# Scatters that add in DRAM instead of a sum over four rows at the end (mixer and MoE block, one core)

## The chip, the cores and the metric

The kernel runs on 1 core of one Trainium2 chip. The metric is the device time of one execution in microseconds (us), as a median of runs.

## The reference, cut to what matters

512 tokens of 1024 values pass a mixer sub-layer and then a mixture-of-experts (MoE) sub-layer. Only the latter is touched here:

```
logits = ht @ w_router + b_router                 # 512 tokens, 32 experts
top_val, top_idx = top_k(logits, 4); gate = softmax(top_val)
for each expert e, for its tokens:
    hg  = x @ w_gu[e] + b_gu[e]                   # 1024 -> 2048
    gt  = min(hg[:, :1024], 7); up = clip(hg[:, 1024:], -7, 7)
    act = (up + 1) * gt * sigmoid(1.702 * gt)
    yb  = act @ w_down[e] + b_down[e]             # 1024 -> 1024
y[token] = sum over its 4 experts of gate * yb    # 2048 assignments, 4 per token
x = x + gate2 * rms_norm(y, moe_post_g)
```

All is float32. The weights of the 32 experts are 12 MB each.

## The kernel before, in words

The order of work on each engine is written out by hand, with semaphores between the engines. Up to some 620 us the mixer runs. Then the router: PE, ACT and DVE compute the top 4, sort the experts by their number of tokens and build tables, in which column by column stand the row of a token (`token_of`), the row of an assignment (`asg_of`, 4 x token + k) and the gate (`gate_of`). The columns of the small blocks are turned to row numbers of half rows in `tok_s` and `asg_s` (lines 1169 to 1173).

The experts then run in 16 pairs, `pair(j, nxt)` on every engine: the expert of rank j with up to 128 tokens as the "big block", the expert of rank 31-j with up to 64 tokens as the "small block", whose rows are cut into halves so that it fills 128 partitions. What an expert has beyond its block goes to extra blocks behind the pairs (`over_block`); with these inputs there is one. The weights stream from DRAM in units of 1 MB through eight buffers `craw`; SP issues a unit when its buffer is free (line 348, 349). For a big block each unit is split by ACT (line 666) and DVE (line 1089) into a high and a low part in `csplit`, and PE multiplies in three passes (line 1653, with `xe` the tokens and `ae` the activations). The small block is multiplied without splitting (line 1664).

POOL (GpSimd) moves the rows. For each pair, in this order: gather the next pair's tokens from `h2_rows` in DRAM (`gather_big`, line 1374, into `xg`; `gather_small`, line 1385, into `xgs`), choose biases (lines 1392, 1397), scatter the pair's weighted results into `y_rows` in DRAM (`scatter_big` from `yg`, line 1418; `scatter_small` from `ys`, line 1427), then set the next labels (lines 1402 to 1411), for which it waits until the scatters have landed. `y_rows` has a row for each of the 2048 assignments, so that each is written once. Behind the pairs POOL runs a loop of 16 turns, of which as many do an extra block as there are, and then tells SP that all is there (`moe_done`).

At the end SP reads `y_rows` in eight DMAs of 1 MB into `yt` (line 461), DVE adds the four rows of each token (lines 1282, 1284), ACT squares and takes the root (lines 788, 790), DVE scales and adds to x2 (lines 1275, 1277), for four tiles of 128 tokens, and SP stores each tile (line 464).

Of the kernel before, what the change touches and what calls it, by code (L numbers as in the profile page):

```python
# [25 lines left out]
P = 128  # L26
# [42 lines left out]
def build(nc, x, cond, ada_w, ada_b, mix_pre_g, mix_post_g, w_in, sc_conv, sc_out, cf_conv, cf_conv_b,  # L69
          cf_ln_g, cf_ln_b, cf_out, cf_out_b, pool_w, pool_scale, w_o, moe_pre_g, moe_post_g,  # L70
          w_router, b_router, w_gu, b_gu, w_down, b_down, out):
    with ExitStack() as ctx:
# [86 lines left out]
        csplit4 = at("csplit4", o_s + 16 * KB, [P, SPL, 2, 2 * D], F32R)  # L159
        csplit = [csplit4[:, (u + 1) % SPL] for u in range(SPL)]  # L160
        scrap2 = at("scrap2", o_2, [P, D])
        yt = at("yt", o_ht, [P, TT, TOP_K, D])
        yg = at("yg", o_misc + 1408 + 1536, [P, D])
        as_ = at("as_", o_misc + 1408 + 1536 + 4 * KB, [P, 4, 2, SMALL])
        o = o_misc + 1408 + 1536
# [46 lines left out]
        eye_b = at("eye_b", o, [P, EXPERTS, 2]); o += 256  # L212
        key = at("key", o, [P, EXPERTS]); o += 128
        dg = at("dg", o, [P, 6, EXPERTS]); o += 768
        asg_s = at("asg_s", o, [P, PAIRS], I32); o += 64
        tok_s = at("tok_s", o, [P, PAIRS], I32); o += 64
        gate_s = at("gate_s", o, [P, PAIRS]); o += 64
        order = at("order", o, [1, EXPERTS], I32); o += 128
# [8 lines left out]
        tok_s_now = at("tok_s_now", o, [P, 1], I32); o += 32  # L227
        asg_s_now = at("asg_s_now", o, [P, 1], I32); o += 32
        gate_s_now = at("gate_s_now", o, [P, 1]); o += 32
        fence = at("fence", o, [P, 5]); o += 32  # L230
        assert o <= o_misc + 1408
        before = at("before", o_2 + 20 * KB + 1024, [P, TT + 1, EXPERTS])
        lT = at("lT", o_2 + 20 * KB, [P, 2, P])
# [3 lines left out]
        gate_of = at("gate_of", o_misc + 14592, [P, P])  # L237
        hots = at("hots", o_2 + 24 * KB, [P, 4, 4, P])
        h2_rows = nc.dram_tensor("h2_rows", (T, D), F32).ap()
        y_rows = nc.dram_tensor("y_rows", (T * TOP_K, D), F32).ap()  # L240
        h2_halves = h2_rows.rearrange("t (h n) -> (t h) n", h=2)
        y_halves = y_rows.rearrange("t (h n) -> (t h) n", h=2)

# [34 lines left out]
            sem("mark_done"), sem("rank_mm"), sem("codes_ready"))  # L278
        logit_read, router_mm, lT_done = sem("logit_read"), sem("router_mm"), sem("lT_done")
        consts2, hots_done, table_mm, tokens_ready = sem("consts2"), sem("hots_done"), sem("table_mm"), sem("tokens_ready")  # L280
        bst_full, bias_hi, bias_ready, route_step, place_mm = (
            sem("bst_full"), sem("bias_hi"), sem("bias_ready"), sem("route_step"), sem("place_mm"))
        unit_full = [sem(f"unit_full{u}") for u in range(RAW)]
        c_hi = sem("c_hi")
        c_lo = sem("c_lo")
# [12 lines left out]
        yt_full = ada1_full  # L298
        stored = x_full
        x2_full = x_full  # L300
        sum_step, sqz_done, stat3, sd3_done, out_ready = (
            sem("sum_step"), sem("sqz_done"), sem("stat3"), sem("sd3_done"), sem("out_ready"))


        def w_in_block(col, i):
# [11 lines left out]
        def _(sp):  # L317
# [138 lines left out]
                    over_loads(j, sp.value_load(order[0:1, ds(code_j // 4, 1)], min_val=0, max_val=EXPERTS - 1))  # L456
            sp.wait_ge(moe_done, 1)
            for t in range(TT):
                of_tile = y_rows[t * P * TOP_K:(t + 1) * P * TOP_K, :].rearrange("(p k) n -> p k n", k=TOP_K)
                for h in range(2):  # L460
                    sp.dma_start(yt[:, t, 2 * h:2 * h + 2, :], of_tile[:, 2 * h:2 * h + 2, :]).then_inc(yt_full[2 * t + h], 16)
            for t in range(TT):
                sp.wait_ge(out_ready, 2 * t + 2)
                sp.dma_start(out[0, t * P:(t + 1) * P, :], x2[:, t, :]).then_inc(stored, 16)
# [4 lines left out]
        def _(act):  # L469
# [313 lines left out]
                    over_block(j)  # L783

            for t in range(TT):
                act.wait_ge(sum_step, 3 * t + 3)
                act.wait_ge(sqz_done, t)
                act.activation(scrap2[:, :], yt[:, t, 0, :], ACT.Square, accum_out=st2[:, 0, t:t + 1]).then_inc(sqz_done, 1)
                act.wait_ge(stat3, 2 * t + 1)
                act.activation(st2[:, 2, t:t + 1], st2[:, 1, t:t + 1], ACT.Sqrt).then_inc(sd3_done, 1)  # L790
# [3 lines left out]
        def _(dve):  # L794
# [374 lines left out]
            for h in range(2):  # L1169
                to = slice(h * SMALL, (h + 1) * SMALL)  # L1170
                dve.tensor_scalar(tok_s[to, :], token_of[small_rows, small_cols], 2.0, float(h), ALU.mult, ALU.add).then_inc(tokens_ready, 1)
                dve.tensor_scalar(asg_s[to, :], asg_of[small_rows, small_cols], 2.0, float(h), ALU.mult, ALU.add).then_inc(tokens_ready, 1)
                dve.tensor_copy(gate_s[to, :], gate_of[small_rows, small_cols]).then_inc(tokens_ready, 1)
            dve.memset(eye_b[:, :, :], 0.0).then_inc(tokens_ready, 1)
            dve.wait_ge(tokens_ready, 9)
            for g in range(4):
                to = slice(g * EXPERTS, (g + 1) * EXPERTS)
                dve.tensor_copy(eye_b[to, :, g % 2], is_at[to, :]).then_inc(tokens_ready, 1)
# [90 lines left out]
            def last_norm(t):  # L1269
                dve.wait_ge(sqz_done, t + 1)  # L1270
                dve.tensor_scalar(st2[:, 1, t:t + 1], st2[:, 0, t:t + 1], 1.0 / D, NORM_EPS, ALU.mult, ALU.add).then_inc(stat3, 1)
                dve.wait_ge(sd3_done, t + 1)
                dve.reciprocal(st2[:, 3, t:t + 1], st2[:, 2, t:t + 1]).then_inc(stat3, 1)
                dve.wait_ge(stat3, 2 * t + 2)
                dve.scalar_tensor_tensor(yt[:, t, 1, :], yt[:, t, 0, :], st2[:, 3, t:t + 1], rows[:, 3, :], ALU.mult, ALU.mult).then_inc(out_ready, 1)
                dve.wait_ge(out_ready, 2 * t + 1)
                dve.tensor_tensor(x2[:, t, :], x2[:, t, :], yt[:, t, 1, :], ALU.add).then_inc(out_ready, 1)

            for t in range(TT):
                for h in range(2):  # L1280
                    dve.wait_ge(yt_full[2 * t + h], 32)
                    dve.tensor_tensor(yt[:, t, 2 * h, :], yt[:, t, 2 * h, :], yt[:, t, 2 * h + 1, :], ALU.add).then_inc(sum_step, 1)
                dve.wait_ge(sum_step, 3 * t + 2)
                dve.tensor_tensor(yt[:, t, 0, :], yt[:, t, 0, :], yt[:, t, 2, :], ALU.add).then_inc(sum_step, 1)
                if t >= 1:
                    last_norm(t - 1)
            last_norm(TT - 1)


        @block.gpsimd  # L1290
        def _(pool):
# [69 lines left out]
            pool.memset(xg[:, :], 0.0).then_inc(consts2, 1)  # L1361
            pool.memset(xgs[:, :], 0.0).then_inc(consts2, 1)
            pool.wait_ge(consts2, 19)
            last_token, last_row = pool.to_reg(T - 1), pool.to_reg(T * TOP_K - 1)
            last_half, last_half_row = pool.to_reg(2 * T - 1), pool.to_reg(2 * T * TOP_K - 1)
# [33 lines left out]
            def labels_big(blk, col):  # L1399

                pool.wait_ge(yg_done, blk + 1)
                pool.tensor_copy(gate_b_now[:, :], gate_of[:, ds(col, 1)]).then_inc(label_b_ready, 1)
                pool.wait_ge(y_put, blk * 16)
                pool.tensor_copy(asg_b_now[:, :], asg_of[:, ds(col, 1)]).then_inc(label_b_ready, 1)

            def labels_small(j):

                pool.wait_ge(ys_done, j + 1)
                pool.tensor_copy(gate_s_now[:, :], gate_s[:, ds(j, 1)]).then_inc(label_s_ready, 1)
                pool.wait_ge(ys_put, j * 16)  # L1410
                pool.tensor_copy(asg_s_now[:, :], asg_s[:, ds(j, 1)]).then_inc(label_s_ready, 1)

            def scatter_big(blk):

                pool.wait_ge(yg_done, blk + 2)
                pool.wait_ge(label_b_ready, blk * 2 + 2)
                pool.tensor_tensor(fence[:, 3:4], fence[:, 1:2], fence[:, 1:2], ALU.add)
                pool.indirect_dma_start(out=y_rows, out_offset=bass.IndirectOffsetOnAxis(ap=asg_b_now[:, 0:1], axis=0),
                                        in_=yg[:, :], in_offset=None,
                                        bounds_check=last_row, oob_is_err=False).then_inc(y_put, 16)  # L1420

            def scatter_small(j):

                pool.wait_ge(ys_done, j + 2)
                pool.wait_ge(label_s_ready, j * 2 + 2)
                pool.tensor_tensor(fence[:, 4:5], fence[:, 1:2], fence[:, 1:2], ALU.add)
                pool.indirect_dma_start(out=y_halves, out_offset=bass.IndirectOffsetOnAxis(ap=asg_s_now[:, 0:1], axis=0),
                                        in_=ys[:, :], in_offset=None,
                                        bounds_check=last_half_row, oob_is_err=False).then_inc(ys_put, 16)

            def pair(j, nxt):
                if nxt is not None:
# [18 lines left out]
            with pool.Fori(0, PAIRS - 1) as j:  # L1451
                pair(j, j + 1)
            pair(PAIRS - 1, None)
            pool.wait_ge(codes_ready, 2)
            n_over = pool.value_load(n_over_i[0:1, 0:1], min_val=0, max_val=MAX_OVER)
            with pool.Fori(0, MAX_OVER) as j:
# [362 lines left out]
```

## Time and profile before

| | us |
|---|---|
| time before, median of 3 runs | 1818.42 (1816.43 to 1819.78) |
| profiled execution, its own time | 1815.69 |
| its span | 1813.9 |
| PE busy | 1621.8 (89%) |
| DVE busy | 1194.0 (66%) |
| ACT busy | 740.2 (41%) |
| POOL busy | 260.5 (14%) |

PE is TensorE, PEld its weight loads, DVE VectorE, ACT ScalarE, POOL GpSimd, SP the engine that only issues DMAs here. The slices divide the span into 40 equal parts of 45.3 us, with the busy share in tenths. "<-" names what an engine waited for. PEclk is the granted clock of TensorE as a share of full speed.

### The profile page before, as it was taken

The page shows a single profiled execution, that of the slowest core. Times are in us where ns is not written, and L with a number is a line of the kernel's source. Part 1 is how long each engine was busy: PE and PEld are TensorE (multiplying, and loading weights), DVE is VectorE, ACT ScalarE, POOL GpSimd, SP SyncE. Part 2 cuts the span into 40 slices and gives each one's busy share as a digit, 9 for nine tenths or more (in the row PEclk, how much of TensorE's full clock was granted, in tenths as well). Part 3 has the DMA queues.
Part 4 walks back from the last instruction along what each step waited for, and adds up shares of the span by engine and source line. Part 5 has one row for each costly group of instructions (what it writes and reads, how often), then busy time and mean ns, then how long its engine had stood idle before and what let it go on. Part 6 is the DMA issues. An engine that isn't in the chain of part 4 may idle for free.

```text
span 1813.9 us, 20833 instructions
## 1 busy us (share of the span) xinstructions
PE 1621.8 (89%) x7154; PEld 1137.5 (63%) x7154; DVE 1194.0 (66%) x1173; ACT 740.2 (41%) x676; POOL 260.5 (14%) x328
## 2 busy tenths in 40 slices
PE   2999999999999659999999999999999999999670
PEld 2788888887778446665565565666556566655450
DVE  5788888888778786564565555557555555655355
ACT  3322222223462344463454455356354534634331
POOL 0000000000002230211231221122122112111000
PEclk8899999999999869999999999999999999999795
DMA  7233333333457838999999999999999999999715
GB/s 290 84 93 107 101 93 93 93 93 116 140 174 268 293 105 349 412 405 421 406 406 405 419 404 406 423 406 403 411 411 404 400 421 401 403 409 393 316 48 232
DMA packets 170733, 528.50 MB, mean 291 GB/s; under 512 B 13709, under 2 KB 105869, under 8 KB 117963
## 3 DMA queue, kind: packets, MB, share of 16 engines
q1 hardware_dynamic: 158636, 494.52, 70.0%
q0 software_dynamic: 12064, 33.57, 5.1%
q8 instruction: 17, 0.28, 0.1%
q14 instruction: 16, 0.13, 0.0%
HBM read 520.17 MB, written 17.30 MB: 296 GB/s over the span
## 4 chain that ended last, share of the span: by engine, by line
PE 66%; DMA 13%; DVE 9%; issue 8%; ACT 3%; SPq 0%; POOL 0%; POOLq 0%; ACTq 0%; DVEq 0%
PE ps L1653 29%; PE ps L1664 9%; PE ps L1502 8%; PE ps L1503 8%; PE ps L1504 8%; DMA craw<-in_w_down_dram 7%; ACT csplit L666 2%; DMA craw<-in_w_gu_dram 2%; DMA ada_ring<-in_ada_w_dram 1%; DVE ae L1190 1%; DVE csplit L1089 1%; PE ps L1679 1%; DVE acc L831 1%; DMA prow<-in_cf_conv_dram 1%; PE ps L1689 1%
## 5 line engine op out<-in xcount | busy, mean ns | idle before, releaser
L1089 DVE TENSOR_TENSOR csplit<-craw,csplit 128x2048 fp32r<-128x2048 f32 x204 | 464.2, 2291 | 318.2 <-ACT csplit L666 318.1
L666 ACT ACTIVATE csplit<-craw 128x2048 fp32r<-128x2048 f32 x204 | 389.8, 1913 | 323.8 <-DMA craw<-in_w_down_dram 148.6
L1653 PE MATMUL ps<-csplit,xe 128*128 128x512 f32 x1632 | 377.0, 392 | 0.8 <-DVE csplit L1089 0.8
L1653 PEld LDWEIGHTS ps<-csplit,xe 128*128 128x128 f32 x1632 | 309.2, 190 | 66.7 <-DVE csplit L1089 1.5
L1653 PE MATMUL ps<-csplit,ae 128*128 128x512 f32 x816 | 217.3, 423 | 41.0 <-DVE ae L1190 41.0
L1502 PE MATMUL ps<-hT,split 128*128 128x512 f32 x576 | 227.4, 395 | 2.5 <-DVE hT L846 2.5
L1664 PE MATMUL ps<-craw,xs 128*64 128x512 f32 x1024 | 226.8, 595 | 0.0
L1503 PE MATMUL ps<-hT,split 128*128 128x512 f32 x576 | 225.2, 391 | 0.0
L1504 PE MATMUL ps<-hT,split 128*128 128x512 f32 x576 | 225.1, 391 | 0.0
L1653 PEld LDWEIGHTS ps<-csplit,ae 128*128 128x128 f32 x816 | 163.4, 205 | 82.8 <-issue 47.8
L866 DVE SCALAR_TENSOR_TENSOR cv<-v,pcol,cv 128x512 f32<-128x512 f32 x240 | 180.3, 751 | 7.3
L1664 PEld LDWEIGHTS ps<-craw,xs 128*64 128x64 f32 x1024 | 70.7, 137 | 135.7 <-issue 133.8
L1502 PEld LDWEIGHTS ps<-hT,split 128*128 128x128 f32 x576 | 108.8, 189 | 26.4 <-issue 3.8
L820 DVE TENSOR_TENSOR split<-raw,split 128x1024 fp32r<-128x1024 f32 x104 | 117.8, 1166 | 10.0 <-ACT split L488 9.9
L1503 PEld LDWEIGHTS ps<-hT,split 128*128 128x128 f32 x576 | 108.8, 189 | 23.5 <-issue 1.2
L1504 PEld LDWEIGHTS ps<-hT,split 128*128 128x128 f32 x576 | 108.8, 189 | 22.9
L1664 PE MATMUL ps<-craw,as__125 128*64 128x512 f32 x512 | 116.7, 598 | 0.6
L712 ACT ACTIVATE sgm<-gt 128x1024 f32<-128x1024 f32 (+1 forms) x33 | 28.1, 851 | 210.6 <-DVE gt L1195 210.6
L1195 DVE TENSOR_SCALAR gt<-ps 128x1024 f32<-128x1024 f32 (+1 forms) x33 | 31.8, 963 | 112.8 <-PE ps L1653 112.8
L494 ACT ACTIVATE split<-raw 128x1024 fp32r<-128x1024 f32 x64 | 66.6, 1055 | 81.5 <-PE ps L1504 81.5
L1664 PEld LDWEIGHTS ps<-craw,as__125 128*64 128x64 f32 x512 | 34.5, 136 | 64.9 <-issue 64.9
L1345 POOL DMA_DIRECT2D ada_ring<-in_ada_w_dram x8 | 4.5, 568 | 476.6 <-PE ps L1504 400.7
(295 smaller groups left out, 1626.7 us busy)
## 6 DMA issues: line engine op xcount, KB each, us to landing
craw<-in_w_gu_dram SPq DMA_DIRECT2D x264, 1024.0 KB, 14.2
craw<-in_w_down_dram SPq DMA_DIRECT2D x132, 1024.0 KB, 10.5
raw<-in_w_in_dram SPq DMA_DIRECT2D x72, 512.0 KB, 4.0
ada_ring<-in_ada_w_dram POOLq DMA_DIRECT2D x32, 512.0 KB, 5.6
ada<-in_ada_w_dram SPq DMA_DIRECT2D x8, 1024.0 KB, 23.1
yt<-y_rows SPq DMA_DIRECT2D x8, 1024.0 KB, 11.9
raw<-in_sc_out_dram SPq DMA_DIRECT2D x8, 512.0 KB, 4.8
raw<-in_cf_out_dram SPq DMA_DIRECT2D x8, 512.0 KB, 3.7
```

What stands on the lines that cost most here:

```text
L494: act.activation(split[:, s, 0, 0:cols], raw[:, s, 0:cols], ACT.Copy).then_inc(w_hi, 1)
L666: act.activation(csplit[q][:, 0, :], craw[slot][:, :], ACT.Copy).then_inc(c_hi, 1)
L712: act.activation(sgm[:, 0:cols], gt[:, 0:cols], ACT.Sigmoid, scale=ALPHA).then_inc(sgm_done, 1)
L820: dve.tensor_tensor(split[:, s, 1, 0:cols], raw[:, s, 0:cols], split[:, s, 0, 0:cols].bitcast(F32), ALU.subtract).then_inc(w_lo, 1)
L866: dve.scalar_tensor_tensor(cv[:, i, :], src, wt, cv[:, i, :], ALU.mult, ALU.add).then_inc(conv, 1)
L1089: dve.tensor_tensor(csplit[q][:, 1, :], craw[slot][:, :], csplit[q][:, 0, :].bitcast(F32), ALU.subtract).then_inc(c_lo, 1)
L1195: dve.tensor_scalar(gt[:, 0:cols], gate, LIMIT, None, ALU.min).then_inc(gt_done, 1)
L1502: pe.matmul(ps[:, s, :], w_hi_k, moving[:, 0, k, :], start=(kk == 0), stop=False)
L1503: pe.matmul(ps[:, s, :], w_hi_k, moving[:, 1, k, :], start=False, stop=False)
L1504: last = pe.matmul(ps[:, s, :], w_lo_k, moving[:, 0, k, :], start=False, stop=(kk == len(ks) - 1))
L1653: last = pe.matmul(ps[:, b, :], stand[:, a, k, :], csplit[q][:, w, col:col + HALF], start=False, stop=(end and a == 1))
L1664: last = pe.matmul(ps[h * SMALL:(h + 1) * SMALL, b, :], stand, craw[slot][:, col:col + HALF], start=False, stop=(end and r == len(stands) ...
```

## The change

`y_rows` gets one row per token (512 rows, 2 MB). POOL fills it with zeros from `xg`, which it has just zeroed, by four DMAs. Both scatters get `compute_op=ALU.add`, so that the DMA adds to the row in DRAM, and use token rows (`token_of`, `tok_s`); `asg_s` goes. Two DMAs that add may not meet on a row, so the small scatter waits until the big one of its pair has landed, and the last small one must have landed before the extra blocks begin. The end reads four tiles of 512 KB, and DVE adds no rows; ACT waits for the reads themselves.

```diff
-        yt = at("yt", o_ht, [P, TT, TOP_K, D])
+        yt = at("yt", o_ht, [P, TT, 2, D])
...
-        y_rows = nc.dram_tensor("y_rows", (T * TOP_K, D), F32).ap()
+        y_rows = nc.dram_tensor("y_rows", (T, D), F32).ap()
...
             for t in range(TT):
-                of_tile = y_rows[t * P * TOP_K:(t + 1) * P * TOP_K, :].rearrange("(p k) n -> p k n", k=TOP_K)
-                for h in range(2):
-                    sp.dma_start(yt[:, t, 2 * h:2 * h + 2, :], of_tile[:, 2 * h:2 * h + 2, :]).then_inc(yt_full[2 * t + h], 16)
+                sp.dma_start(yt[:, t, 0, :], y_rows[t * P:(t + 1) * P, :]).then_inc(yt_full[t], 16)
...
-                act.wait_ge(sum_step, 3 * t + 3)
+                act.wait_ge(yt_full[t], 32)
...
-                dve.tensor_scalar(asg_s[to, :], asg_of[small_rows, small_cols], 2.0, float(h), ALU.mult, ALU.add).then_inc(tokens_ready, 1)
...
             for t in range(TT):
-                for h in range(2):
-                    dve.wait_ge(yt_full[2 * t + h], 32)
-                    dve.tensor_tensor(yt[:, t, 2 * h, :], yt[:, t, 2 * h, :], yt[:, t, 2 * h + 1, :], ALU.add).then_inc(sum_step, 1)
-                dve.wait_ge(sum_step, 3 * t + 2)
-                dve.tensor_tensor(yt[:, t, 0, :], yt[:, t, 0, :], yt[:, t, 2, :], ALU.add).then_inc(sum_step, 1)
-                if t >= 1:
-                    last_norm(t - 1)
-            last_norm(TT - 1)
+                last_norm(t)
...
             pool.wait_ge(consts2, 19)
+            for t in range(TT):
+                pool.dma_start(y_rows[t * P:(t + 1) * P, :], xg[:, :]).then_inc(y_zero, 16)
...
             def labels_big(blk, col):
...
                 pool.wait_ge(y_put, blk * 16)
-                pool.tensor_copy(asg_b_now[:, :], asg_of[:, ds(col, 1)]).then_inc(label_b_ready, 1)
+                pool.tensor_tensor(fence[:, 5:6], fence[:, 1:2], fence[:, 1:2], ALU.add)
+                pool.tensor_copy(asg_b_now[:, :], token_of[:, ds(col, 1)]).then_inc(label_b_ready, 1)
...
             def labels_small(j):
...
                 pool.wait_ge(ys_put, j * 16)
-                pool.tensor_copy(asg_s_now[:, :], asg_s[:, ds(j, 1)]).then_inc(label_s_ready, 1)
+                pool.tensor_tensor(fence[:, 6:7], fence[:, 1:2], fence[:, 1:2], ALU.add)
+                pool.tensor_copy(asg_s_now[:, :], tok_s[:, ds(j, 1)]).then_inc(label_s_ready, 1)
...
             def scatter_big(blk):
...
                 pool.indirect_dma_start(out=y_rows, out_offset=bass.IndirectOffsetOnAxis(ap=asg_b_now[:, 0:1], axis=0),
-                                        in_=yg[:, :], in_offset=None,
-                                        bounds_check=last_row, oob_is_err=False).then_inc(y_put, 16)
+                                        in_=yg[:, :], in_offset=None, compute_op=ALU.add,
+                                        bounds_check=last_token, oob_is_err=False).then_inc(y_put, 16)
...
             def scatter_small(j):
                 pool.wait_ge(ys_done, j + 2)
                 pool.wait_ge(label_s_ready, j * 2 + 2)
+                pool.wait_ge(y_put, j * 16 + 16)
                 pool.tensor_tensor(fence[:, 4:5], fence[:, 1:2], fence[:, 1:2], ALU.add)
                 pool.indirect_dma_start(out=y_halves, out_offset=bass.IndirectOffsetOnAxis(ap=asg_s_now[:, 0:1], axis=0),
-                                        in_=ys[:, :], in_offset=None,
-                                        bounds_check=last_half_row, oob_is_err=False).then_inc(ys_put, 16)
+                                        in_=ys[:, :], in_offset=None, compute_op=ALU.add,
+                                        bounds_check=last_half, oob_is_err=False).then_inc(ys_put, 16)
...
             pool.wait_ge(tokens_ready, 2)
+            pool.wait_ge(y_zero, TT * 16)
             gather_big(0, 0)
...
             pair(PAIRS - 1, None)
+            pool.wait_ge(ys_put, PAIRS * 16)
             pool.wait_ge(codes_ready, 2)
...
             pool.wait_ge(y_put, PAIRS * 16)
-            pool.wait_ge(ys_put, PAIRS * 16)
             pool.engine_nop().then_inc(moe_done, 1)
```

## Rows read from the trace of the kernel before

**Rows 1.** The page: engines; GB/s of the 40 slices; queue, packets, MB, share.
```profile
PE 1621.8 (89%) x7154; PEld 1137.5 (63%) x7154; DVE 1194.0 (66%) x1173; ACT 740.2 (41%) x676; POOL 260.5 (14%) x328
...
GB/s 290 84 93 107 101 93 93 93 93 116 140 174 268 293 105 349 412 405 421 406 406 405 419 404 406 423 406 403 411 411 404 400 421 401 403 409 393 316 48 232
...
q0 software_dynamic: 12064, 33.57, 5.1%
```
**Rows 2.** Stretches: us, busy PE, PEld, DVE, ACT, POOL, clock, DMA share, GB/s.
```profile
1476.00:1480.00 4.00, 4.00 (x24) 1.93 (x22) 0.00 (x0) 1.06 (x1) 0.00 (x0) 1.00 1.02 426
...
1504.00:1508.00 4.00, 4.00 (x22) 1.45 (x20) 4.00 (x3) 3.68 (x3) 0.00 (x0) 1.00 0.86 330
```
**Rows 3.** One pair: a piece of the chain (start, us), then the timeline.
```profile
1472.51 8.80 DMA craw<-in_w_down_dram
...
1477.38 1.23 PE L1707 MATMUL ps<-ident,ua 128*128 128x128 f32 x8
1478.93 1.91 ACT L666 ACTIVATE csplit<-craw 128x2048 fp32r<-128x2048 f32 x1 [8.34 <-DMA craw<-in_w_down_dram]
1486.91 7.36 PE L1653 MATMUL ps<-csplit,ae 128*128 128x512 f32 x24 [2.34 <-DVE ae L1190]
```
**Rows 4.** Stretches of whole pairs, from one big scatter to the next.
```profile
868.71:933.55 64.84, 61.52 (x274) 39.01 (x273) 36.83 (x22) 31.39 (x23) 13.76 (x16) 0.97 1.01 410
...
1447.43:1511.28 63.85, 61.50 (x275) 38.96 (x274) 36.80 (x22) 31.33 (x23) 13.13 (x16) 0.97 0.99 408
```
**Rows 5.** Timeline of the end: start, us, engine, line, what.
```profile
1776.63 4.28 SPq L461 DMA_DIRECT2D yt<-y_rows  x8
1781.59 1.23 DVE L1282 TENSOR_TENSOR yt<-yt 128x1024 f32<-128x1024 f32 x1 [25.08 <-DMA yt<-y_rows]
...
1786.59 1.06 ACT L788 ACTIVATE scrap<-yt 128x1024 f32<-128x1024 f32 x1 [20.32 <-DVE yt L1284]
...
1787.76 1.28 ACT L790 ACT_TABLE_LOAD   x1
...
1807.90 0.20 ACT L790 ACTIVATE st<-st 128x1 f32<-128x1 f32 x1 [1.84 <-DVE st L1271]
...
1809.66 1.23 DVE L1277 TENSOR_TENSOR x<-x,yt 128x1024 f32<-128x1024 f32 x1
```
**Rows 6.** Timeline at the start of the MoE part.
```profile
664.11 0.20 POOL L1370 COPY tok_b_now<-token_of 128x1 int32<-128x1 int32 x1 [26.56 <-DVE gate_of L1166]
664.17 0.17 DVE L1172 TENSOR_SCALAR asg_s<-asg_of 64x16 int32<-64x16 int32 x1
```
**Rows 7.** DMA issues of the page: count, KB each, median us to landing.
```profile
ada_ring<-in_ada_w_dram POOLq DMA_DIRECT2D x32, 512.0 KB, 5.6
...
xg<-h_rows,tok_b_now POOLq DMA_INDIRECT x17, 10.4
y_rows<-yg,asg_b_now POOLq DMA_INDIRECT x17, 8.8
```
**Rows 8.** Timeline of POOL and PE in one pair.
```profile
1447.43 1.03 POOL L1418 DMA_INDIRECT y_rows<-yg,asg_b_now  x1 [0.15 <-issue]
...
1459.51 3.06 POOL L1374 DMA_INDIRECT xg<-h_rows,tok_b_now  x1
...
1497.33 1.03 PE L1689 MATMUL ps<-ident,xg 128*128 128x128 f32 x8
```
**Rows 9.** Hand-over to the extra block: timeline, then the last two big scatters' landing.
```profile
1692.84 1.00 POOL L1418 DMA_INDIRECT y_rows<-yg,asg_b_now  x1 [0.15 <-issue]
...
1699.68 1.00 POOL L1427 DMA_INDIRECT y_rows<-ys,asg_s_now  x1 [0.16 <-issue]
1702.04 1.05 POOL L1374 DMA_INDIRECT xg<-h_rows,tok_b_now  x1 [0.40 <-issue]
...
1709.52 1.97 PE L1689 MATMUL ps<-ident,xg 128*128 128x128 f32 x8 [11.00 <-DMA xg<-h_rows,tok_b_now]
...
DMA to landing us min/median/max: 2.4/4.5/6.7
```

More of the change, by code:

```diff
@@ L214, in build @@
         dg = at("dg", o, [P, 6, EXPERTS]); o += 768
-        asg_s = at("asg_s", o, [P, PAIRS], I32); o += 64
         tok_s = at("tok_s", o, [P, PAIRS], I32); o += 64
@@ L229, in build @@
         gate_s_now = at("gate_s_now", o, [P, 1]); o += 32
-        fence = at("fence", o, [P, 5]); o += 32
+        fence = at("fence", o, [P, 7]); o += 32
         assert o <= o_misc + 1408
@@ L280, in build @@
         consts2, hots_done, table_mm, tokens_ready = sem("consts2"), sem("hots_done"), sem("table_mm"), sem("tokens_ready")
-        bst_full, bias_hi, bias_ready, route_step, place_mm = (
-            sem("bst_full"), sem("bias_hi"), sem("bias_ready"), sem("route_step"), sem("place_mm"))
+        bst_full, bias_hi, bias_ready, route_step, place_mm, y_zero = (
+            sem("bst_full"), sem("bias_hi"), sem("bias_ready"), sem("route_step"), sem("place_mm"), sem("y_zero"))
         unit_full = [sem(f"unit_full{u}") for u in range(RAW)]
@@ L300, in build @@
         x2_full = x_full
-        sum_step, sqz_done, stat3, sd3_done, out_ready = (
-            sem("sum_step"), sem("sqz_done"), sem("stat3"), sem("sd3_done"), sem("out_ready"))
+        sqz_done, stat3, sd3_done, out_ready = (
+            sem("sqz_done"), sem("stat3"), sem("sd3_done"), sem("out_ready"))
         def w_in_block(col, i):
@@ L1171, in _ @@
                 dve.tensor_scalar(tok_s[to, :], token_of[small_rows, small_cols], 2.0, float(h), ALU.mult, ALU.add).then_inc(tokens_ready, 1)
-                dve.tensor_scalar(asg_s[to, :], asg_of[small_rows, small_cols], 2.0, float(h), ALU.mult, ALU.add).then_inc(tokens_ready, 1)
                 dve.tensor_copy(gate_s[to, :], gate_of[small_rows, small_cols]).then_inc(tokens_ready, 1)
             dve.memset(eye_b[:, :, :], 0.0).then_inc(tokens_ready, 1)
-            dve.wait_ge(tokens_ready, 9)
+            dve.wait_ge(tokens_ready, 7)
             for g in range(4):
@@ L1363, in _ @@
             pool.wait_ge(consts2, 19)
-            last_token, last_row = pool.to_reg(T - 1), pool.to_reg(T * TOP_K - 1)
-            last_half, last_half_row = pool.to_reg(2 * T - 1), pool.to_reg(2 * T * TOP_K - 1)
+            for t in range(TT):
+                pool.dma_start(y_rows[t * P:(t + 1) * P, :], xg[:, :]).then_inc(y_zero, 16)
+            last_token, last_half = pool.to_reg(T - 1), pool.to_reg(2 * T - 1)
             def gather_big(blk, col):
@@ L1443, in _ @@
             pool.wait_ge(tokens_ready, 2)
+            pool.wait_ge(y_zero, TT * 16)
             gather_big(0, 0)
-            pool.wait_ge(tokens_ready, 13)
+            pool.wait_ge(tokens_ready, 11)
             gather_small(0)
```

## The prediction
> **What bounds the kernel now.** I read the page first. PE is busy 89% of the span, and from the 19th slice on the DMA engines move 400 to 423 GB/s nearly everywhere [rows 1]. That is the loop over 16 expert pairs, and both are near their limit in it. The question is which ends last.
>
> So next I read one pair in stretches of 4 us [rows 2]. In the middle of the pair the DMA engines are full (share 1.02, 426 GB/s), at its end there is air (0.86, 330 GB/s). PE is full in both.
>
> The chain of waits and the timeline show where it is not [rows 3]. A weight unit of `w_down`, issued at 1472.5 when its buffer came free, lands 8.8 us later. ACT has waited 8.34 us for the one before it. The transpose that `ae` needs had ended by 1478.6, but `ae` is made behind those units on ACT and DVE, and PE waits 2.34 us for it. PE's hole is made by DMA. Every pair has it: a pair takes 64.84 us with PE busy 61.52 early in the loop, and 63.85 with 61.50 late in it [rows 4], so the hole is 3.3 and 2.35 us and the rest is the same. Each us by which `w_down` lands later is paid.
>
> The end is a chain of its own [rows 5]: reads, then DVE, which adds four rows, scales and adds again for each tile, with ACT's square and root in between.
>
> **The start.** POOL issues four writes of 512 KB after its memset and waits for them. It sits idle for 26.56 us there, until the tables come at 664.11 [rows 6]. Four issues of about 1 us (as its indirect ones, [rows 8]) and a landing of 5.6 us, as the 512 KB loads on its queue [rows 7], need 10. Cost 0; without that cover it would be those 10 us. The two dropped conversions of labels took 0.17 us each [rows 6], ahead of the small gather that PE's first pair waits for: -0.3 us (bounds -0.6 and 0).
>
> **The pairs.** First, two one-column additions on POOL, about 0.2 us each (as the copy in [rows 6]), in the slack counted next: 0.
>
> Second, the small scatter waits until the big one has landed, which takes 8.8 us from its issue [rows 7]; today it is issued right behind it. Behind it on POOL stand the labels and the next pair's two gathers. The big gather, at 1459.5 today, moves to about 1467 and lands 10.4 us later, at 1478; PE turns these tokens at 1497.3 [rows 7, 8]. So 19 us are spare: 0. If the two scatters together took over 19 us more, the excess would be paid in each pair.
>
> Third, accumulation. The reference has 2048 assigned rows of 4 KB, 8.39 MB. (It fits the page: q0 moved 33.57 MB [rows 1]; less 32 loads of 512 KB [rows 7], 16.78, leaves 16.79 for the gathers and the scatters.) Now each row must be read from DRAM too. No row shows an accumulating DMA. Lower bound: the read runs beside the write, 0. One more pass is 0.52 MB a pair, 1.23 us at 426 GB/s [rows 2]; by q0's share (5.1% of 1813.9 us for 33.57 MB) it is 1.45 us. Upper bound: read, add and write follow on each other as three passes, two more than today: 2.5 to 2.9 us a pair. I take one pass, 1.23 us, for it is what the bytes say and plain traffic is the nearest row.
>
> How much of it is paid? The scatters run ahead of the `w_down` landings, and the engines are full when these land [rows 2, 3]: that says all of it. The two pairs of [rows 4] moved 64.84 x 410 = 26.58 MB and 63.85 x 408 = 26.05 MB; the difference is 1.25 us of DMA time, and 0.99 us of period: 0.8 of it. The air at the pair's end can take some. I take 0.8, so 1.0 us a pair. Scatters 0 to 14 have a pair behind them: 15 x 1.0 = **+15 us**, bounds 0 and 15 x 2.9 = +43.
>
> The Trainium skill ("Collectives: The Full Stack", section "The bandwidth ceiling: the fold count and why AG ≠ RS ≠ AR") says that a reducing transfer reads two sources through one read ring and so runs at about half a copy's rate, while the addition itself is free. By that rule the loop would pay a full second pass, 15 x 1.23 = 18 us as an estimate, and by the trace, which shows no such transfer, anything from 0 on stays open.
>
> **The hand-over to the extra block.** Here the new order is on the path. Today POOL issues the last big scatter at 1692.84, the last small one at 1699.68 and the block's gather at 1702.04; that lands by 1709.5, and PE, idle for 11.00 us, starts with it [rows 9]. After: the big one lands 6.7 us after issue [rows 9], 1699.5, and some 1 us later for its read; the small one goes out at 1701, lands 6.7 + 0.5 later at 1708.2, and only then comes what leads to the gather. From the end of the small one's issue (1700.68) to the gather's it took 1.36 us: 1709.6. The weight loads are still coming, so I give the gather about the 7.4 us of today: 1717, less the start of tokens on PE as today, **+7.4 us**. If the gather meets emptier engines it is +4, if accumulating is slow +12. Behind it wait PE, ACT and DVE with the whole block. The block's own last scatter landed in 2.4 us [rows 9] and carries few rows: +0.5 (0 to +2).
>
> **The end** [rows 5]. Today the first read is issued at 1776.63, DVE starts at 1781.59, and x2 is done at 1810.89. After, four reads of 512 KB: the first 1 MB took 4.96 us, half of it is 1.23 us less, so tile 0 is there at 1780.4. From the square's start to the end of the table load it took 1786.59 to 1789.04, 2.45 us (the load lay beside additions, and is exposed now); from the root to the end of the addition 1807.90 to 1810.89, 2.99. Tile 0 is done at 1785.9. The other three take some 0.1 us more than that each, for the step of DVE ahead of the root, 3.1 us: 1795.2. Their reads are down by 1784.1 and not late. 1810.9 - 1795.2 = **-15.7 us** (bounds -17.5 and -13). Late next is DVE: two passes of 1.2 to 1.3 us a tile.
>
> **Sum.** -0.3 + 15 + 7.4 + 0.5 - 15.7 = +6.9 us. The profiled execution took 1815.7 us (span 1813.9), which gives 1822.6. The median of the runs, 1818.4, is 2.7 us above it: the forecast is 1825.3 us.
>
> **Rivals.**
> A, faster: the second read is free, because what is full is the side that writes SBUF, or because the pair's air takes it. For it: the air in [rows 2]; a scatter loads that side least. Against: `w_down` is waited for with the engines full. Loop 0, hand-over +6: -9.5, 1809 us.
> B, much slower: a row costs three passes. For it only that the rows must return before they are written. Loop 15 x 2.5 = 37, hand-over +9: +31, 1849 us. It decides from some 1.5 extra passes on.
> C, slower by order alone: big scatter, small scatter, gather as one chain on POOL. It decides once the two landings grow by over 19 us together; 2 us beyond would be 30 us in 15 pairs, 1855 us with the rest. Against it: the 19 us.
> D, in part: the extra pass is paid to a third, +5: -3.1, 1815 us.
>
> **How the numbers follow.** Forecast 0.53 (own range 1819 to 1835), A 0.24, B 0.11, C 0.03, D 0.09. A measurement of this kernel tells about 0.2%, 3.6 us, from no change. Faster is A and 0.04 of D: 0.28. The same is the rest of D and 0.05 of the forecast's low edge: 0.10. Slower is the rest, 0.62. The range goes from A's value to near B's, 1808 to 1845.
>
> **What would show it.** PE's wait for `ae` grows from 2.3 to 3.3 us in late pairs and their period from 63.9 to 64.9 or more, the DMA share staying at 1.0 (A: 63.9; B: over 66). The big scatter lands 9 to 11 us after issue. POOL gathers about 20 us after the pair's big scatter and PE never waits for `xg` inside the loop (C: it does). PE's hole before the extra block goes from 11.0 to 18 us. From the first read of y to the span's end 37.3 us become about 21.6. I am wrong first of all if adding to rows in DRAM costs the DMA engines nothing, or several times a copy.

## The result and the profile after

The changed kernel takes 1840.16 us in the median (1839.02 to 1843.26, 4 runs); the kernel before took 1818.59 in the same runs. The ratio is 1.0123, with a 95% interval from 1.0105 to 1.014: slower by 21.6 us where +6.9 was forecast. Its profiled execution has a span of 1837.3 us, 23.4 above that of before.

The span splits at five marks that both traces have: the first and the last big scatter of the pairs, PE's first step on the extra block's tokens, that block's own scatter, and the first read of y.

| stretch | before, us | after, us | difference | forecast |
|---|---|---|---|---|
| start to first big scatter | 741.0 | 741.0 | 0.0 | -0.3 |
| first to last big scatter (15 pairs) | 951.8 | 981.5 | **+29.6** | +15 |
| last big scatter to PE's `xg` | 16.7 | 26.9 | **+10.2** | +7.4 |
| PE's `xg` to the extra block's scatter | 57.6 | 56.0 | -1.6 | 0 |
| that scatter to the first read of y | 9.5 | 11.0 | +1.4 | +0.5 |
| first read of y to the span's end | 37.3 | 21.0 | **-16.3** | -15.7 |

The timeline of the changed kernel at these marks (start, us, engine, line, what). The first row answers [rows 8], the next five [rows 9], the last two [rows 5]:

```profile
741.01 1.64 POOL L1410 DMA_INDIRECT y_rows<-yg,asg_b_now  x1 [0.16 <-issue]
...
1722.47 1.59 POOL L1410 DMA_INDIRECT y_rows<-yg,asg_b_now  x1
1732.60 0.18 POOL L1419 TENSOR_TENSOR fence<-fence 128x1 f32<-128x1 f32 x1 [8.54 <-DMA y_rows<-yg,asg_b_now]
1733.23 1.55 POOL L1420 DMA_INDIRECT y_rows<-ys,asg_s_now  x1 [0.44 <-issue]
...
1744.45 1.07 POOL L1364 DMA_INDIRECT xg<-h_rows,tok_b_now  x1 [0.42 <-issue]
...
1749.39 1.97 PE L1683 MATMUL ps<-ident,xg 128*128 128x128 f32 x8 [21.23 <-DMA xg<-h_rows,tok_b_now]
...
1805.37 1.61 POOL L1410 DMA_INDIRECT y_rows<-yg,asg_b_now  x1 [0.45 <-issue]
...
1816.33 1.76 SPq L458 DMA_DIRECT2D yt<-y_rows  x4
1819.59 1.06 ACT L785 ACTIVATE scrap<-yt 128x1024 f32<-128x1024 f32 x1 [15.04 <-DMA yt<-y_rows]
```

Read it for the end first: SP issues at 1816.33, ACT has tile 0 at 1819.59, and 1837.3 is the end. That gain came in full. Then the hand-over: POOL waits 8.54 us for the big scatter's landing, issues the small one, and gathers only 11.2 us after that; PE has been idle for 21.23 us.

The loop of the changed kernel, which answers [rows 3] and [rows 4]: first the chain and the timeline of one pair, then stretches of a few us of it, then whole pairs (columns as in [rows 2]). The two whole pairs are cut 2 us ahead of each big scatter, at the one-column operation that POOL does before it.

```profile
1299.11 11.12 DMA craw<-in_w_down_dram
...
1307.86 1.91 ACT L663 ACTIVATE csplit<-craw 128x2048 fp32r<-128x2048 f32 x1 [10.65 <-DMA craw<-in_w_down_dram]
...
1315.84 7.32 PE L1647 MATMUL ps<-csplit,ae 128*128 128x512 f32 x24 [4.66 <-DVE ae L1186]
...
1302.00:1306.00 4.00, 4.00 (x22) 1.81 (x20) 0.00 (x0) 0.00 (x0) 0.00 (x0) 1.00 1.00 415
...
1330.00:1334.00 4.00, 3.94 (x18) 1.24 (x18) 3.82 (x2) 3.92 (x4) 1.74 (x1) 1.00 0.63 233
...
1004.29:1070.28 65.99, 61.49 (x271) 39.32 (x272) 36.79 (x23) 31.38 (x23) 13.46 (x18) 0.95 1.00 398
1070.28:1137.82 67.54, 62.26 (x275) 39.72 (x273) 36.76 (x23) 31.48 (x23) 14.99 (x19) 0.95 0.97 389
```

The `w_down` unit on the chain lands 11.12 us after its issue, not 8.80. ACT waits 10.65 us for the one before it, not 8.34, and PE 4.66 us for `ae`; over the pairs this wait is 3.5 to 5.8 us, where it was 2.3 to 3.4. Near its end, from 1330 to 1334, the pair still has air (0.63): it comes behind the `w_down` landings and does not help them. The whole loop, before and then after, each with queue q0 in the same stretch:

```profile
741.02:1692.84 951.82, 906.15 (x4048) 573.72 (x4048) 542.02 (x326) 457.89 (x321) 198.67 (x233) 0.98 0.99 405
q0 software_dynamic: 6496, 15.30, 4.1%
```

```profile
741.01:1722.47 981.46, 915.45 (x4047) 581.41 (x4047) 542.27 (x326) 458.54 (x321) 218.07 (x262) 0.97 0.98 393
q0 software_dynamic: 7456, 15.31, 6.2%
```

The engines' share stays at 0.98 to 0.99 and the rate falls from 405 to 393 GB/s: the engines work all the time and deliver fewer of the counted bytes per us. Queue q0, which carries POOL's gathers and scatters, moves the same 15.3 MB by the count and needs 60.9 us (6.2% of 981.5) instead of 39.0 (4.1% of 951.8). So what the additions read of their rows stands in no byte count, but it takes time: 21.8 us, or 1.46 us for each of the 15 pairs.

PE's part of the loop by groups, from the kernel before and then from the changed one (line, engine, operation, shape, count | busy us, mean ns | idle before it, releaser):

```profile
L1653 PE MATMUL ps<-csplit,ae 128*128 128x512 f32 x720 | 192.9, 425 | 38.2 <-DVE ae L1190 38.2
```

```profile
L1647 PE MATMUL ps<-csplit,ae 128*128 128x512 f32 x720 | 203.4, 442 | 62.2 <-DVE ae L1186 62.2
...
q0 software_dynamic: 13664, 35.68, 6.5%
```

The last line is queue q0 on the page of the changed kernel, over the whole span. PE waits 24.0 us more for `ae`, and the same 720 matmuls behind the wait take 10.5 us more, as the granted clock behind the hole is lower. Over the first 5 us behind it the clock (1.00 is 2.4 GHz, 0.50 is 1.2) was 0.66 to 0.72 in 11 of the first 14 pairs before and 1.00 in the other three; in the changed kernel it was 0.66 to 0.71 in eight of them and 0.50 to 0.51 in six. (A second hole of PE, for `ua`, shrinks from 5.1 to 1.3 us; together it is 30.7 us, and the loop grew by 29.6.) Over the whole span queue q0 takes 6.5% of 1837.3 us, 119.4 us, instead of 92.5; the 5 us beyond those of the loop are mostly the 2 MB of zeros.

### The profile page after: what moved, and what is told of

Its sections match the earlier page's. It is cut to its first block, busy times and chain, and to the rows that moved or that the text cites. A ratio compares the mean times of both kernels' runs of the same rounds, so it can differ in the third digit from the quotient of the medians.

```text
span 1837.3 us, 20834 instructions
## 1 busy us (share of the span) xinstructions
PE 1629.1 (89%) x7154; PEld 1143.3 (62%) x7154; DVE 1178.9 (64%) x1159; ACT 740.8 (40%) x676; POOL 284.2 (15%) x365
## 4 chain that ended last, share of the span: by engine, by line
PE 43%; DMA 12%; issue 4%; DVE 3%; ACT 2%; SPq 0%; POOLq 0%; POOL 0%; ACTq 0%; DVEq 0%
PE ps L1647 29%; PE ps L1658 11%; DMA craw<-in_w_down_dram 7%; DMA craw<-in_w_gu_dram 3%; ACT csplit L663 2%; PE ps L1673 1%; DVE csplit L1086 1%; DVE ae L1186 1%; DMA y_rows<-yg,asg_b_now 1%; PE ps L1683 1%; PE ps L1719 1%; PE ps L1689 1%; DMA xg<-h_rows,tok_b_now 0%; DMA y_rows<-ys,asg_s_now 0%; PE ps L1709 0%
## 5 line engine op out<-in xcount | busy, mean ns | idle before, releaser
L1647 PE MATMUL ps<-csplit,ae 128*128 128x512 f32 x816 | 227.8, 439 | 64.9 <-DVE ae L1186 64.9
L1647 PEld LDWEIGHTS ps<-csplit,ae 128*128 128x128 f32 x816 | 171.3, 215 | 109.5 <-issue 71.6
L1496 PEld LDWEIGHTS ps<-hT,split 128*128 128x128 f32 x576 | 108.8, 189 | 26.4 <-issue 3.8
```

What stands on the lines that cost most here:

```text
L1496: pe.matmul(ps[:, s, :], w_hi_k, moving[:, 0, k, :], start=(kk == 0), stop=False)
L1647: last = pe.matmul(ps[:, b, :], stand[:, a, k, :], csplit[q][:, w, col:col + HALF], start=False, stop=(end and a == 1))
```

## The experiments

**Without the addition, all waits kept.** The changed kernel, both scatters plain; the sum over the four experts is left out.

```diff
-   in_=yg[:, :], in_offset=None, compute_op=ALU.add,
+   in_=yg[:, :], in_offset=None,
...
-   in_=ys[:, :], in_offset=None, compute_op=ALU.add,
+   in_=ys[:, :], in_offset=None,
```

> The changed kernel with the addition taken out of both scatters: same rows, same waits, plain writes (so a row of y keeps only its last writer; the sum is left out). Theory P (the addition is a second pass of DMA work, and the loop's 29.6 us come from it): periods back to about 64.0 us, PE's wait for ae from 4.5 back to 2.4 us, the big scatter landing 8.8 us after issue, time about 30 us below the changed kernel, 1808 to 1811 us. Rival O (the order does it: the later small scatter and the gathers now run into the w_down loads): periods stay at 66 to 67 us and the time at 1836 to 1840 us.

Measured: 1809.65 us, ratio 0.9954 (0.9938 to 0.9971). The marks in its timeline:

```profile
739.88 1.02 POOL L1410 DMA_INDIRECT y_rows<-yg,asg_b_now  x1 [0.16 <-issue]
...
1691.85 0.99 POOL L1410 DMA_INDIRECT y_rows<-yg,asg_b_now  x1
1698.65 0.18 POOL L1419 TENSOR_TENSOR fence<-fence 128x1 f32<-128x1 f32 x1 [5.81 <-DMA y_rows<-yg,asg_b_now]
...
1708.82 1.05 POOL L1364 DMA_INDIRECT xg<-h_rows,tok_b_now  x1 [0.41 <-issue]
...
1716.40 1.97 PE L1683 MATMUL ps<-ident,xg 128*128 128x128 f32 x8 [18.87 <-DMA xg<-h_rows,tok_b_now]
```

The loop is 952.0 us, that of the kernel before. All 29.6 us hang on `compute_op`, and none on order. The hand-over is 24.6 us: the waits alone bring it from 16.7 to 24.6, the addition 2.3 more. This is also rival A run out: were the addition free, the change would have gained 8 to 9 us.

The loop varies from one profile to the next: in the seven versions here with each scatter issued once and plain, and PE without added work, it lies between 951.3 and 955.5 us, and in the three that add with both scatters between 981.5 and 983.8 us. A difference of 2 to 4 us in one loop says little; the 30 us are clear.

**The waits alone**, in the kernel before.

```diff
 def scatter_small(j):
     ...
+    pool.wait_ge(y_put, j * 16 + 16)
...
 pair(PAIRS - 1, None)
+pool.wait_ge(ys_put, PAIRS * 16)
```

> The kernel before with only the two new waits (small scatter behind the big one's landing, last small scatter's landing ahead of the extra block). Theory P: the loop does not move (first to last big scatter 952 us as before), the hand-over grows by 7 to 8 us, so 1825 to 1828 us. Rival O: the loop grows by some 30 us, 1850 us or more.

Measured: 1824.09 us, ratio 1.0027 (1.0012 to 1.0041). Loop 952.7 us (743.44 to 1696.14), hand-over 24.2 us (1696.14 to 1720.31). So +0.9 and +7.5; rival O falls, and with it rival C of the prediction. The order costs what the forecast said, and only at the hand-over.

**Each scatter twice, plain.** In the kernel before each of the two scatters is issued again into a second table, and the waits on `y_put` and `ys_put` count both.

```diff
 pool.indirect_dma_start(out=y_rows, ..., in_=yg[:, :], ...).then_inc(y_put, 16)
+pool.indirect_dma_start(out=y_dup, ..., in_=yg[:, :], ...).then_inc(y_put, 16)
...
 pool.indirect_dma_start(out=y_halves, ..., in_=ys[:, :], ...).then_inc(ys_put, 16)
+pool.indirect_dma_start(out=y_dup_halves, ..., in_=ys[:, :], ...).then_inc(ys_put, 16)
...
```

> The kernel before with each scatter issued a second time into another table, plain, so that each pair has 0.52 MB more plain traffic. Theory P (an addition costs what one more pass of the bytes costs, and any added traffic in the full stretch is paid by PE's hole and its clock): loop +20 to +32 us, 1838 to 1850 us, PE's wait for ae at 4 to 4.7 us. Rival S (the addition is much dearer than a copy of the same bytes): the loop grows by under 12 us, under 1831 us.

Measured: 1850.6 us, ratio 1.0175 (1.0156 to 1.0193). Loop 984.4 us, +32.6, just above the 20 to 32 that were expected; rival S, under 12 us, falls. PE's group and the queue, both in the loop (743.95 to 1728.38):

```profile
L1661 PE MATMUL ps<-csplit,ae 128*128 128x512 f32 x720 | 203.9, 443 | 63.0 <-DVE ae L1192 63.0
...
q0 software_dynamic: 9856, 23.38, 6.0%
```

The same bytes moved once more, with no addition anywhere, give the same picture as the changed kernel: 63.0 us of waiting for `ae` (62.2 there) and matmuls of 443 ns (442). Queue q0 takes 59.1 us, 20.0 more than before, where the additions took 21.8 more. In the loop an addition costs what one more plain pass costs. That the engines do the same with both is not shown: one pass writes other rows, the other reads those that it writes. And this pass is not 1.23 us a pair. 8.39 MB more, of which 15 of 16 pairs count, made the loop longer by 32.6 us, 2.2 us a pair, with 1.34 us of packets.

**Two tables.** The changed kernel with a table for the small blocks, so that the two scatters needn't wait for each other. The end reads 4 MB and adds once.

```diff
+y_small = nc.dram_tensor("y_small", (T, D), F32).ap()
-y_halves = y_rows.rearrange("t (h n) -> (t h) n", h=2)
+y_halves = y_small.rearrange("t (h n) -> (t h) n", h=2)
...
-pool.wait_ge(y_put, j * 16 + 16)
...
-pool.wait_ge(ys_put, PAIRS * 16)      # ahead of the extra blocks
...
+sp.dma_start(yt[:, t, 1, :], y_small[t * P:(t + 1) * P, :]).then_inc(yt_full[t + 4], 16)
...
+dve.tensor_tensor(yt[:, t, 0, :], yt[:, t, 0, :], yt[:, t, 1, :], ALU.add).then_inc(sum2, 1)
```

> The changed kernel with a table of its own for the small blocks: both scatters still add, but neither waits for the other, and the extra block does not wait for the small one; the end reads both tables, 4 MB, and adds once. Theory P: the loop stays at 981 us, the hand-over is back from 26.9 to about 17.5 us, the end is 4 to 5 us longer than that of the changed kernel: 1834 to 1836 us. Rival O: the loop falls by over 20 us, under 1815 us.

Measured: 1836.91 us, ratio 1.0116 (1.0092 to 1.0139). Loop 981.6 us, hand-over 18.4 (1722.04 to 1740.40), end 26.4. The hand-over's 8.5 us come back, 5.4 of them go to the longer end, and the loop keeps its 30 us. Two tables don't save the change.

**The end alone.** The kernel before, whose end reads the first of the four rows and adds nothing; the sum is left out.

```diff
-for h in range(2):
-    sp.dma_start(yt[:, t, 2 * h:2 * h + 2, :], of_tile[:, 2 * h:2 * h + 2, :]).then_inc(yt_full[2 * t + h], 16)
+sp.dma_start(yt[:, t, 0, :], of_tile[:, 0, :]).then_inc(yt_full[t], 16)
...
-(the three additions of rows)
-last_norm(t - 1)
+last_norm(t)
```

> The kernel before whose end reads only the first of the four rows of each token and adds none (the sum over the four experts is left out); nothing else changes. It measures the end's part by itself. Expected: from the first read of y to the span's end 37.3 us become 21, -16 us, so 1802 to 1803 us. If the end was worth less than the profile's chain says, under 10 us.

Measured: 1799.97 us, ratio 0.9912 (0.989 to 0.9934), so some 16 us (0.88%). Its profile has 21.7 us from the first read of y (1774.97) to the end of the span (1796.7).

**The addition by itself.** In the stretch in which the DMA engines are quiet, before the tables, POOL writes 512 KB of zeros plainly and then adds 512 KB of zeros to the same rows, each awaited.

```diff
+pool.wait_ge(y_zero, TT * 16)
+pool.dma_start(y_rows[0:P, :], xg[:, :]).then_inc(y_zero, 16)
+pool.wait_ge(y_zero, (TT + 1) * 16)
+pool.dma_start(y_rows[0:P, :], xg[:, :], accum_op=ALU.add).then_inc(y_zero, 16)
+pool.wait_ge(y_zero, (TT + 2) * 16)
...
-pool.wait_ge(y_zero, TT * 16)      # ahead of the first gather
```

> The changed kernel with two more DMAs in the quiet stretch before the tables are ready, each waited for alone: 512 KB of zeros written plainly, then 512 KB of zeros added to the same rows of DRAM. It prices the addition without contention. Theory P (one pass more): the plain one lands 3 to 4.5 us after issue, the adding one 1.2 to 2 us later than that. Rival S (slow addition): the adding one takes 4 us more or above. The time of the whole stays that of the changed kernel within 3 us, as POOL waits 24 us there anyway.

Measured: 1841.92 us, ratio 1.0137 (1.0111 to 1.0162). The stretches of 1 us of both transfers (the last two columns are the DMA engines' share and GB/s):

```profile
645.07 0.53 POOL L1356 DMA_DIRECT2D y_rows<-xg  x1 [5.40 <-DMA y_rows<-xg]
648.54 0.89 POOL L1358 DMA_DIRECT2D y_rows<-xg  x1 [2.94 <-DMA y_rows<-xg]
...
646.00:647.00 1.00, 0.00 (x0) 0.00 (x0) 0.86 (x5) 0.19 (x1) 0.00 (x0) 0.50 0.88 356
647.00:648.00 1.00, 0.44 (x2) 0.45 (x3) 0.47 (x3) 0.00 (x0) 0.00 (x0) 0.50 0.45 176
...
650.00:651.00 1.00, 0.00 (x0) 0.00 (x0) 0.86 (x5) 0.00 (x0) 0.00 (x0) 0.50 1.26 115
651.00:652.00 1.00, 0.09 (x1) 0.12 (x1) 0.96 (x6) 0.40 (x1) 0.00 (x0) 0.50 0.92 168
652.00:653.00 1.00, 1.00 (x3) 0.77 (x4) 1.00 (x6) 0.74 (x2) 0.00 (x0) 0.50 0.99 197
653.00:654.00 1.00, 1.00 (x4) 0.82 (x3) 1.00 (x7) 0.46 (x2) 0.00 (x0) 0.50 0.25 45
```

The plain write lands 3.2 us after issue and keeps the engines for 0.88 + 0.45 = 1.33 us. The addition lands after 5.5 us and keeps them for 1.26 + 0.92 + 0.99 + 0.25 = 3.42 us; its four rows count 525 KB in all, like the plain one's 532. Alone, adding takes 2.6 times a write, 2.1 us more. The landing, 2.3 us later, lies above what theory P gave (1.2 to 2) and below rival S (4 or more). In the loop, where others' packets are under way beside it, less of it shows: 1.46 us a pair by q0's share.
The Trainium skill ("Collectives: The Full Stack", section "The bandwidth ceiling: the fold count and why AG ≠ RS ≠ AR") has the reducing step of a collective at about half the rate of its copy, for its two source reads, and the addition itself free. In the loop the runs agree in size, for an adding scatter costs no more than a second plain one (29.6 against 32.6 us). By itself the adding transfer of this kernel took 2.6 times a write, not twice, and that measurement stands.

**Does the clock pay part of it?** PE gets matmuls without a use, in a bank of PSUM that is free, to work through its hole: 8 in the kernel before, 14 in the changed one.

```diff
 pe.wait_ge(yg_done, j + 1)
+for _ in range(8):      # 14 in the changed kernel
+    pe.matmul(ps[:, 2, :], hot_b[:, 0, :], bias[:, 0:HALF], start=True, stop=True)
 down_bias(j)
```

> The kernel before with 8 matmuls without a use (bank 2, which is free then) on PE ahead of the down bias of each pair, some 1.8 us, so that PE works through most of its hole of 2.4 us. Theory K (the clock falls after the hole and its price is the hole's second part): the ae matmuls of the pairs fall from 192.9 us to 170 to 180, the loop by 10 to 20 us, 1800 to 1808 us. Rival: the clock falls for another reason, and the extra matmuls gain nothing or cost up to 10 us.

Measured: 1818.25 us, ratio 1.0007 (0.9996 to 1.0017). PE's groups in it:

```profile
L1653 PE MATMUL ps<-csplit,ae 128*128 128x512 f32 x720 | 176.8, 399 | 13.7 <-DVE ae L1190 13.7
...
L1715 PE MATMUL ps<-ident,ua 128*128 128x128 f32 x60 | 11.1, 307 | 16.6 <-DVE ua L1202 16.6
```

The matmuls do get faster, 192.9 to 176.8 us, as expected, and the loop's granted clock goes from 0.98 to 1.00. But the 10 to 20 us of gain that were expected don't come: PE now arrives earlier at the small block's `ua` and waits 16.6 us there instead of 5.1, and the loop is 954.4 us. In the kernel before, the next wait takes back what the slow clock behind the hole costs.

> The changed kernel with 14 such matmuls, some 3.2 us of its hole of 4.5 us. Theory K: the ae matmuls fall from 203.4 us to 170 to 180 and the loop from 981 to about 955 to 965 us, so 1815 to 1825 us; the DMA part of the addition, the longer hole, stays. Rival: 1840 us or above.

Measured: 1834.4 us, ratio 1.0103 (1.008 to 1.0126). The matmuls fall from 203.4 to 175.3 us, the wait for `ua` rises from 1.3 to 18.0, and the loop falls from 981.5 to 974.8. The expectation of 16 to 26 us less in the loop was wrong; 6.7 us came, in one profile of each. (The intervals of the two ratios, 1.0123 and 1.0103, overlap, so the time of the whole shows this gain only weakly.)

The fair comparison is between like kernels. With PE kept busy in both, the loop goes from 954.4 to 974.8 us, 20.4 us or 1.36 us a pair, and that is what the additions take of the DMA engines, 21.8 us by q0's share. With PE left idle in both it goes from 951.8 to 981.5, 29.6 us. So about two thirds of the cost fit the DMA engines' time, and some 9 us more come only where PE stands idle in its hole and is slower behind it. How deep the clock falls doesn't follow from one hole's length: in the run without the addition one hole of 2.7 us was followed by 0.50, and three of 3.2 to 3.4 us by 1.00.

**A part of the dose.** The changed kernel in which only the small blocks' scatters add; the sum is incomplete.

```diff
-   in_=yg[:, :], in_offset=None, compute_op=ALU.add,
+   in_=yg[:, :], in_offset=None,
```

> The changed kernel where only the small blocks' scatters add and the big blocks' are plain writes (the sum is incomplete). All waits stay. Theory P: the loop grows by the small rows' share of 29.6 us only, so it lies between 952 and 981.5 us, and near 960 if the small blocks have a quarter of the rows. Rival: a cost per adding scatter and not per byte, half of the 30, 967 us.

Measured: 1816.91 us, ratio 1.0002 (0.9992 to 1.0012). The loop is 960.8 us (741.55 to 1702.34), +9.0, 30% of the 29.6. Evaluating the reference's router on these inputs gives 656 of the 2048 rows to the small blocks, 32%. Queue q0 takes 4.9% of this loop, 8.1 us more than before. The cost goes by rows: half of it, 967 us, was what a cost by scatters would have given. With the spread of the plain loops the 9.0 us are 5 to 9.5, so that little of the first part can have gone into the pair's air for nothing; that none does isn't shown.

**Versions that keep the plain scatters.** The end costs the kernel before 37.3 us, and ahead of it lie 15 empty turns of POOL's loop. Two edits were tried: one of the three additions on POOL, and an early signal.

```diff
-for h in range(2):
-    dve.wait_ge(yt_full[2 * t + h], 32)
-    dve.tensor_tensor(yt[:, t, 2 * h, :], yt[:, t, 2 * h, :], yt[:, t, 2 * h + 1, :], ALU.add).then_inc(sum_step, 1)
+dve.wait_ge(yt_full[2 * t], 32)
+dve.tensor_tensor(yt[:, t, 0, :], yt[:, t, 0, :], yt[:, t, 1, :], ALU.add).then_inc(sum_step, 2)
...
+pool.wait_ge(yt_full[2 * t + 1], 32)
+pool.tensor_tensor(yt[:, t, 2, :], yt[:, t, 2, :], yt[:, t, 3, :], ALU.add).then_inc(sum_p, 1)
```

> The kernel before whose end has one of the three additions per tile on POOL instead of DVE; nothing of the loop is changed. DVE's part of a tile falls from 6.6 to 5.4 us; the reads of 8 MB (19 us) stay. Expected: the end falls from 37.3 to 32 to 34 us, 1812 to 1815 us. Rival: POOL's addition takes more than 5 us a tile or slows DVE, and the end stays or grows.

Measured: 1820.25 us, ratio 1.0014 (1.0 to 1.0027). The timeline shows why:

```profile
1792.68 2.71 POOL L1470 TENSOR_TENSOR yt<-yt 128x1024 f32<-128x1024 f32 x1 [2.63 <-DMA yt<-y_rows]
1793.22 3.24 DVE L1278 TENSOR_TENSOR x<-x,yt 128x1024 f32<-128x1024 f32 x1
```

POOL's addition takes 2.33 us where it runs alone, and DVE's, 1.23 us elsewhere, takes 3.24 beside it. The end is 39.7 us, where 32 to 34 were expected. The rival held.

```diff
 with pool.If(j < n_over):
     ...
     pool.wait_ge(y_put, j * 16 + (PAIRS + 1) * 16)
+    pool.tensor_tensor(fence[:, 5:6], fence[:, 1:2], fence[:, 1:2], ALU.add).then_inc(moe_done, 1)
...
-pool.engine_nop().then_inc(moe_done, 1)       # behind the loop; now once at the start
...
-sp.wait_ge(moe_done, 1)
+sp.wait_ge(y_put, PAIRS * 16)
+sp.wait_ge(ys_put, PAIRS * 16)
+sp.wait_ge(moe_done, n_over + 1)
```

> As the one before, and POOL tells SP of the extra block's landing inside that block's turn, not behind the 15 empty turns of its loop, which lie on the chain between the last scatter and the first read of y (6.5 us). SP waits for the scatters of the pairs itself. Expected: from the last scatter's issue to the first read 9.5 us become 3 to 3.5 us, and with the additions on POOL the time is 1805 to 1810 us, faster than both kernels. If the empty turns were not on the path, as the one before.

Measured, with POOL's additions: 1813.66 us, ratio 0.9981 (0.9969 to 0.9992), where 1805 to 1810 us were expected. The first read comes 2.7 us after the last scatter, but the end is 40.5 us.

> The kernel before with only the early signal: SP starts reading y when the extra block's scatter has landed, not behind POOL's 15 empty turns; all additions stay on DVE. The run with both showed 2.7 us from the last scatter to the first read where 9.5 had been, and its longer end (40.5 us) gave 3 us of that back. Expected here: 2.7 us and an end of 37.3 us, so 6.8 us below the kernel before, about 1810 us. If the reads then collide with something, the end grows above 38 us and the gain is under 5 us.

Measured, the early signal alone: 1812.59 us, ratio 0.997 (0.9958 to 0.9982).

```profile
1772.57 1.02 POOL L1421 DMA_INDIRECT y_rows<-yg,asg_b_now  x1 [0.47 <-issue]
1775.05 0.18 POOL L1467 TENSOR_TENSOR fence<-fence 128x1 f32<-128x1 f32 x1 [1.46 <-DMA y_rows<-yg,asg_b_now]
...
1775.26 4.50 SPq L463 DMA_DIRECT2D yt<-y_rows  x8
```

2.7 us lie between the last scatter and the first read, where 9.5 were, and the end is 37.3 us as before. The medians are 4.6 us apart, 5.5 by the ratio; 6.8 was expected. Of the versions that compute the whole it has the lowest median, though its interval and that of the version before overlap. It beats both kernels, by 0.3% and by 1.5%.

## Why the prediction was right in its sign and wrong in a size

- **The start** (-0.3): POOL's idle time covers the zeros; it still waits 24.08 us for the tables. First scatter at 741.0 in both. Right within its bounds.
- **Accumulation in the loop** (+15): this is the step that failed in size. The mechanism is as written: one more pass through full DMA engines, `w_down` late, PE's hole longer. The run without `compute_op` gives the whole stretch back, and the second plain scatter reproduces it. The term was put at half of what it measured: 29.6 us, 1.97 a pair, where 1.0 stood. Three things make the difference. The price of 1.23 us was the byte count at the peak rate; the packets' time in the loop was 1.46, the 1.45 by q0's share that the prediction had and passed over. The factor 0.8 for air was wrong: with PE kept busy 20.4 of the 21.8 us are paid, and [rows 4] made one difference of 0.99 us carry a slope. And some 9 us come only with PE idle in its hole. The prediction had no term for that, since the two pairs of [rows 4] have the same PE time; behind the longer holes of the changed kernel the clock fell further.
- What stays open: the four loops that are compared, with PE kept busy and with PE idle, are one profile each, so the 9 us are known to some 4 us. And the second plain scatter took 2.2 us a pair with 1.34 of packets; no run of it has PE kept busy.
- **The waits inside the loop** (0): right. The loop with the two waits alone is 0.9 us longer, and PE never waits for `xg` in it. In the changed kernel POOL gathers 23 us after the big scatter (1272.93 to 1295.90 in one pair); 20 was forecast.
- **The hand-over** (+7.4): right for the waits, +7.5 and +7.9 in the two runs that have them without the addition; the addition brought 2.3 to 2.7 more. The big scatter landed 10.0 us after issue, where 7.7 had been assumed, and the small one 8.5, where 7.2 had. Some 1.6 us more went between a landing and POOL's next issue. The gather gave 2.5 back, for it landed after 4.9 us, not 7.4.
- **The extra block** (0): 56.0 us for 57.6. In the versions with plain scatters it lies between 55.9 and 57.6, so nothing is shown to have changed.
- **The last scatter** (+0.5): 1.4 us.
- **The end** (-15.7): right, -16.3, and 16 us in the run that changes the end alone. DVE's two passes are what is late next: 3.08 us a tile.
- Of the rivals, A is what the kernel would be with a free addition: 1809 us was written, and the run without the addition took 1809.65. B had the loop at +37 and the time at 1849 us. The measured 29.6 lies nearer to that than to the forecast's 15, and 1840.16 us lies nearer to B's time than to the forecast's 1825.3 and outside the forecast's own 1819 to 1835; only the wide range, which was drawn to reach near B, holds it. B's reason did not hold in the loop, where an addition took one further pass of packets (21.8 us; the plain one 20.0) and not two. By itself it took 1.6 passes more (2.1 of 1.33 us), which is where B was to begin. C fell. The signs to look for were right except in size: in late pairs the wait for `ae` grew to 3.7 to 4.0 us where 3.3 was written, and the periods to 65.2 to 66.5 where 64.9 was, in one of them over the 66 that was B's sign. The big scatter's landing, 10.6 us in the median, was as written; PE's hole before the extra block was 21.2 us where 18 was.

## What to carry to other kernels

An accumulating DMA moves work from a short end to wherever the scatters run. Where the DMA engines are full there, price the added bytes by what a doubled plain transfer does to that loop, not by the peak rate: here they cost 29.6 us, 1.6 times the 18.5 us that the peak rate gives. In all, 8.4 MB of additions cost 30 us in the loop and 10 at the hand-over, 7.5 to 8 of these by the order that they force, and saved 16. Look for idle turns and late signals at the end first: the early signal gained 5 us with a few lines.

## What the runs showed of the hardware that was not expected

- Adding 512 KB to rows in DRAM keeps the DMA engines for 3.42 us where writing them takes 1.33, and lands after 5.5 us instead of 3.2; the byte counts of the profile don't show the rows read. POOL's issue of a big scatter takes 1.62 us with the addition, 1.03 without.
- PE's matmuls behind the hole took 203.4 us for 720 in the changed kernel and 175.3 with the hole filled. Yet filling it gained nothing in one kernel and 6.7 us of loop in the other: here a faster clock was only worth what the next wait left of it.
- DVE's addition of 128x1024 went from 1.23 to 3.24 us beside one on POOL, and POOL's from 2.33 to 2.71.
